# Expert weights streamed in twelve slots of 1792 columns, and expert features taken in two halves of four 448-column chunks

**Trace summary.** The page is one execution under the profiler, slowest core; times in us unless marked ns, Lnnn a source line. Parts: engine busy times, 40 slices in busy tenths (PEclk is TensorE's granted clock), DMA queues, the critical chain, the costliest instruction groups (busy, mean ns, idle before and its releaser), DMA issues.

```text
span 2138.6 us, 79758 instructions
## 1 busy us (share of the span) xinstructions
PE 1919.6 (90%) x37566; PEld 1625.6 (76%) x37566; DVE 541.2 (25%) x1076; ACT 348.6 (16%) x632; POOL 44.9 (2%) x58
## 2 busy tenths in 40 slices
PE   8999988999999999879888888988889888889887
PEld 6877967999977789668767767677777677677775
DVE  7384454455344745420000000000000000000011
ACT  2233212434212142111010010000100100100001
POOL 0000000000000000000000000000000000000000
PEclk9999999999999999979999999999999999999999
DMA  8421034445333300527888988978888888889883
GB/s 325 127 82 61 3 120 189 150 166 178 138 118 101 109 34 3 203 104 286 308 322 299 336 310 303 336 285 306 309 302 334 292 304 317 313 325 345 338 305 121
DMA packets 70356, 476.17 MB, mean 223 GB/s; under 512 B 8976, under 2 KB 11184, under 8 KB 14808
## 3 DMA queue, kind: packets, MB, share of 16 engines
q1 hardware_dynamic: 65312, 451.27, 56.8%
q0 software_dynamic: 4416, 18.65, 2.8%
q10 hardware_dynamic: 304, 1.08, 0.1%
HBM read 462.87 MB, written 10.25 MB: 221 GB/s over the span
## 4 chain that ended last, share of the span: by engine, by line
PE 47%; issue 7%; DVE 0%; DMA 0%; ACT 0%; DVEq 0%
PE bank L456 46%; PE bank L1269 1%; PE bank L1177 0%; PE bank L1188 0%; DMA arena<-tokens_dram,token_i 0%; DVE arena L1714 0%; DVE x L2329 0%; DVE rstd L1712 0%; ACT arena L1317 0%; ACT rstd L1317 0%; DVEq L141 0%; DVE arena L2385 0%
## 5 line engine op out<-in xcount | busy, mean ns | idle before, releaser
L456 PE MATMUL bank<-ring,arena 128*32 128x128 f32 (+2 forms) x27040 | 980.0, 302 | 151.2 <-issue 150.0
L456 PEld LDWEIGHTS bank<-ring,arena 128*32 128x32 f32 (+1 forms) x27040 | 811.0, 113 | 297.2 <-issue 201.7
L456 PE MATMUL bank<-arena,ring 128*128 128x280 f32 (+2 forms) x1856 | 432.7, 395 | 18.7 <-DVE arena L1941 7.8
L456 PEld LDWEIGHTS bank<-arena,ring 128*128 128x128 f32 (+1 forms) x1856 | 339.8, 192 | 97.8 <-issue 22.1
L1317 ACT ACTIVATE arena<-bank 128x384 f32<-128x384 f32 (+11 forms) x367 | 155.7, 454 | 1403.4 <-PE bank L456 1272.1
L2338 DVE TENSOR_TENSOR arena<-arena,bank 128x384 f32<-128x384 f32 x56 | 31.0, 554 | 1013.0 <-PE bank L456 1013.0
L456 PE MATMUL bank<-arena 64*64 64x64 f32 (+17 forms) x4688 | 161.2, 235 | 12.3 <-ACT arena L1317 5.4
L456 PEld LDWEIGHTS bank<-arena 64*64 64x64 f32 (+8 forms) x4688 | 137.3, 132 | 35.4 <-issue 23.1
L456 PE MATMUL bank<-h_hi,fw_hi 128*128 128x280 f32 x352 | 104.1, 296 | 5.1 <-DVE h_lo L2214 5.1
L456 PE MATMUL bank<-h_lo,fw_hi 128*128 128x280 f32 x352 | 103.6, 294 | 0.0
L456 PE MATMUL bank<-h_hi,w_lo 128*128 128x280 f32 x352 | 103.4, 294 | 0.0
(11 more groups left out here) (248 smaller groups left out, 941.1 us busy)
## 6 DMA issues: line engine op xcount, KB each, us to landing
ring<-wstream_dram SPq DMA_DIRECT2D x427, 1024.0 KB, 5.6
parts_dram<-zeros_dram POOLq DMA_DIRECT2D x1, 2112.0 KB, 14.0
s<-s_dram POOLq DMA_DIRECT2D x2, 1024.0 KB, 13.8
o_rw_dram<-s POOLq DMA_DIRECT2D x2, 1024.0 KB, 12.5
arena<-parts_dram POOLq DMA_DIRECT2D x2, 1024.0 KB, 11.0
x<-x_dram SPq DMA_DIRECT2D x2, 560.0 KB, 4.7
y_dram<-arena SPq DMA_DIRECT2D x4, 264.0 KB, 2.2
arena<-s_b_dram POOLq DMA_DIRECT2D x2, 512.0 KB, 6.5
```

The source lines that it names most:

```text
L456: return nc.tensor.matmul(out, lhsT, rhs, start=start, stop=stop, **k)
```

**Timings so far.**

| What | Before |
|---|---|
| median of three runs | 2148.05 us |
| profiled execution, its own time | 2140.49 us |
| span of the profile | 2138.6 us |
| TensorE matmul busy | 1919.6 us (90%), x37566 |
| TensorE weight load busy | 1625.6 us (76%) |
| VectorE / ScalarE busy | 541.2 us / 348.6 us |
| granted TensorE clock, mean | 0.958 |
| expert stage, 1100 to 2000 us, per 100 us: TensorE busy | 82.30 to 89.12 us |
| the same: share of the DMA engines | 0.79 to 0.92 |
| the same: GB/s | 294 to 351 |
| the same: granted clock | 0.93 to 0.98 |

**Task.**

```python
def swiglu(h, w1, w3, w2):
    return (jax.nn.silu(h @ w1) * (h @ w3)) @ w2

def moe_ffn(h, w_router, w1, w3, w2):
    logits = (h @ w_router).astype(jnp.float32)
    top_v, top_i = lax.top_k(logits, TOP_K)
    gates = jax.nn.softmax(top_v, axis=-1)
    combine = jnp.sum(jax.nn.one_hot(top_i, N_EXPERTS, dtype=jnp.float32) * gates[..., None], axis=-2)
    ...
    for e in range(N_EXPERTS):
        out = out + combine[..., e:e + 1] * swiglu(h, w1[e], w3[e], w2[e])
    return out
```

**Patch.** The features of an expert are taken in two halves of 1792 instead of seven groups of 512. A product with w1 or w3 now has 448 moving columns (one of four chunks of a half) and fills a bank of its own for each group of 32 tokens, so that w1 takes three banks and w3 three. SiLU, the multiplication and the copies of the transposed activation work on one token group at a time (128 x 448). Each half is transposed in 3 and 4 blocks of 128 for each token group; the w2 products, still of 256 moving columns, all follow the two halves. The rows of w2 are arranged to match, which is done on the host. The expert weights become a stream of their own in slots of 128 x 1792 (896 KiB), 48 to an expert; eight of the twelve slots lie in the room of the old ring and four in other parts of the SBUF arena. The bytes of the weights are the same. The small list products write to bank 7 behind the w2 results, their result is copied to SBUF once, the row number is computed in one instruction and some semaphores are merged.

```diff
-FW = 512
-NG = DE // FW
 CAP = 96
 GT = 32
 NJ = CAP // GT
-WC = FW // 4
+NQ = P // GT
+SG = 2
+WC = DE // SG // NQ
+NB = DE // NQ // P
+SB = (3, 4)
+DQ = D // NQ
...
-S_EXPERT = 6 * NG
-assert S_DENSE % RING == 0 and S_EXPERT % RING == 0
+ESLOT = NQ * WC
+IN_RING = RING * SLOT // ESLOT
+ERING = 12
+BESIDE = (6720, 23872, 25664, 27456)
+S_UP, S_DOWN = 2 * SG * DC, DE * D // P // ESLOT
+S_EXPERT = S_UP + S_DOWN
+assert S_DENSE % RING == 0 and S_EXPERT % ERING == 0 and S_DOWN * ESLOT * P == DE * D
...
-def expert_slots():
-
-    order = []
-    for g in range(NG):
-        order += [("w1", g, 0), ("w1", g, 1), ("w3", g, 0), ("w3", g, 1)]
-        if g >= 2:
-            order += [("w2", g - 2, 0), ("w2", g - 2, 1)]
-    return order + [("w2", g, i) for g in (NG - 2, NG - 1) for i in range(2)]
-
-
-ORDER = expert_slots()
-SLOT_OF = {k: n for n, k in enumerate(ORDER)}
-assert len(ORDER) == S_EXPERT
-
-
-TURN = {SLOT_OF["w3", g, 1] + 2: g for g in range(NG)}
-TURN_SEL, LIST, TURN_GATHERED = 10, 14, SLOT_OF["w3", NG - 1, 1]
-COMBINE = {28 + i: (2 * i, 2 * i + 1) for i in range(4)}
-
-
-LAST_BANKS = ((0, 1, 6, 7), (2, 3, 4, 5))
+def up_slot(s, kind, q):
+    return (2 * s + kind) * DC + q
+
+
+def down_at(c, q):
+    b = NQ * c + q
+    n = ESLOT // DQ
+    return S_UP + b // n, b % n * DQ
+
+
+LIST = up_slot(0, 1, 4)
+TURN_0 = up_slot(1, 0, 2)
+TURN_1, TURN_SEL, TURN_GATHERED = 6, 8, 12
+COMBINE = {16 + i: (2 * i, 2 * i + 1) for i in range(4)}
+
+
+LISTED = DQ
+LAST_BANKS = ((3, 4, 5, 0), (1, 2, 6, 7))
...
+        rooms = ring.rearrange("p r n -> p (r n)")
+
+        def eslot(n):
+            n %= ERING
+            return rooms[:, n * ESLOT:n * ESLOT + ESLOT] if n < IN_RING else ar(BESIDE[n - IN_RING], ESLOT)
...
+            for s in range(ERING):
+                sp.wait_ge(S["weights_used"], S_DENSE - RING + (min(s + 1, IN_RING) * ESLOT - 1) // SLOT + 1)
+                sp.dma_start(eslot(s), a["estream"][s]).then_inc(eslot_in[s], 16)
+            with sp.Fori(1, E * S_EXPERT // ERING) as r:
+                for s in range(ERING):
+                    sp.wait_ge(S["weights_used"], r * ERING + (S_DENSE + s - ERING + 1))
+                    sp.dma_start(eslot(s), a["estream"][bass.ds(r * ERING + s, 1)].rearrange("o p n -> (o p) n"))\
+                        .then_inc(eslot_in[s], 16)
...
+            def expert_arrived(i, n):
+                pe.wait_ge(eslot_in[n % ERING], (i * (S_EXPERT // ERING) + (n // ERING + 1)) * 16 + eslot_from[n % ERING])
+
+            def up_products(i, s, kind, q):
+
+                n = up_slot(s, kind, q)
+                expert_arrived(i, n)
+                w = eslot(n).rearrange("p (k m) -> p k m", k=NQ)
+                for j in range(NJ):
+                    for k in range(NQ):
+                        last = mm(pools[NJ * kind + j][quarter(k), 0:WC], he[:, q, quarter(j)], w[:, k, :], q == 0, q == DC - 1)
+                last.then_inc(S["weights_used"], 1)
+
+            def turn_act(i, s):
+
+                pe.wait_ge(S["eup_act"], i * (SG * NJ) + (s + 1) * NJ)
+                b0 = SB[0] * s
+                for j in range(NJ):
+                    for b in range(SB[s]):
+                        last = nc.tensor.transpose(pools[NJ * (1 - s) + j][:, b * P:(b + 1) * P], act_e[:, j, (b0 + b) * P:(b0 + b + 1) * P],
+                                                   ident[:])
+                    last.then_inc(S["et_ps"], 1)
+
+            def down_products(i, c):
+
+                b, part = c // NQ, c % NQ
+                if c == 0:
+                    pe.wait_ge(S["y_row_out"], i + 1)
+                if c == NQ * SB[0]:
+                    pe.wait_ge(S["et_out"], i * (SG * NJ) + SG * NJ)
+                for q in (0, NQ - 1):
+                    if down_at(c, q)[1] == 0 or q and down_at(c, q)[1] < q * DQ:
+                        expert_arrived(i, down_at(c, q)[0])
+                for t in range(NJ):
+                    for q in range(NQ):
+                        n, at_ = down_at(c, q)
+                        last = mm(pools[6 + t // 2][quarter(q), t % 2 * DQ:t % 2 * DQ + DQ], at[:, b, t, quarter(part)],
+                                  eslot(n)[:, at_:at_ + DQ], c == 0 and t != 1, c == NB * NQ - 1, skip_group_check=True)
+                if any(down_at(c, q)[1] + DQ == ESLOT for q in range(NQ)):
+                    last.then_inc(S["weights_used"], 1)
+
             def expert(i, last_of=None):
 
-                for n, (kind, g, part) in enumerate(ORDER):
-                    pe.wait_ge(slot_in[n % RING], (i * (S_EXPERT // RING) + (S_DENSE // RING + n // RING + 1)) * 16)
-                    if n == 0:
-                        pe.wait_ge(S["he_out"], i * 2 + 2)
-                    if kind == "w1" and part == 0:
-
-                        pe.wait_ge(S["eup_silu"], i * NG + (g + 1))
-                    if kind == "w3" and part == 0:
-
-                        pe.wait_ge(S["eup_act"], i * NG + (g + 1))
-                    if kind != "w2":
-                        w = slot(n).rearrange("p (k m) -> p k m", k=4)
-                        for c in range(4):
-                            q = 4 * part + c
-                            for j in range(NJ):
-                                for k in range(4):
-                                    last = mm(pools[0 if kind == "w1" else 1][quarter(k), j * WC:(j + 1) * WC], he[:, q, quarter(j)],
-                                              w[:, c, k * WC:(k + 1) * WC], q == 0 and j == 0, q == DC - 1, skip_group_check=True)
-                    else:
-                        if part == 0:
-                            pe.wait_ge(S["et_out"], i * NG + (g + 1))
-                            if g == 0:
-                                pe.wait_ge(S["y_row_out"], i + 1)
-                        w = slot(n).rearrange("p (j m) -> p j m", j=2)
-                        for j in range(2):
-                            b = 2 * part + j
-                            for t in range(NJ):
-                                for k in range(4):
-                                    last = mm(pools[4 + t // 2][quarter(k), t % 2 * 256:t % 2 * 256 + 256], at[:, g % 2, t, quarter(b)],
-                                              w[:, j, k * 256:(k + 1) * 256], g == 0 and b == 0 and t != 1, g == NG - 1 and b == 3,
-                                              skip_group_check=True)
-                    last.then_inc(S["weights_used"], 1)
-                    if n in TURN:
-                        gt = TURN[n]
-                        pe.wait_ge(S["eup_act"], i * NG + (gt + 2))
-                        if gt:
-                            pe.wait_ge(S["et_out"], i * NG + gt)
-                        for t in range(NJ):
-                            last = nc.tensor.transpose(pools[2][:, t * P:(t + 1) * P], act_e[:, t * P:(t + 1) * P], ident[:])
-                        last.then_inc(S["et_ps"], 1)
+                pe.wait_ge(S["he_out"], i * 2 + 2)
+                for s in range(SG):
+                    for kind in range(2):
+                        if s:
+                            if kind == 0:
+                                pe.wait_ge(S["eup_silu"], i * (SG * NJ) + NJ)
+                            else:
+                                pe.wait_ge(S["et_out"], i * (SG * NJ) + NJ)
+                        for q in range(DC):
+                            up_products(i, s, kind, q)
+                            n = up_slot(s, kind, q)
+                            if n == LIST and last_of is None:
+                                list_slots(i + 1)
+                            if n == TURN_0:
+                                turn_act(i, 0)
+                for c in range(NB * NQ):
+                    down_products(i, c)
+                    if c == TURN_1:
+                        turn_act(i, 1)
                     if last_of is None:
-                        if n == LIST:
-                            list_slots(i + 1)
-                        if n == TURN_GATHERED:
+                        if c == TURN_GATHERED:
                             turn_gathered(i + 1)
                     else:
-                        if n == TURN_SEL:
+                        if c == TURN_SEL:
                             turn_sel(last_of)
-                        for c in COMBINE.get(n, ()):
-                            if n == 28:
-                                pe.wait_ge(S["sel_out"], last_of * NJ + NJ)
-                            combine_parts(last_of, c)
+                        if c == min(COMBINE):
+                            pe.wait_ge(S["sel_out"], last_of * NJ + NJ)
+                        for n in COMBINE.get(c, ()):
+                            combine_parts(last_of, n)
...
-            def silu_out(i, g):
-                used(i, SLOT_OF["w1", g, 1] + 1)
-                ac.wait_ge(S["eup_act"], i * NG + (g + 1))
-                fn(sil_e, pools[0][:, 0:NJ * WC], ACT.Silu).then_inc(S["eup_silu"], 1)
-
-            def turned_out(i, g):
```

(161 more changed lines are left out.)

17 lines of the change are left out of this document (7 added, 10 removed).

**Predicted.** TensorE was to bound an expert at about 142 - 14 - 4 = 124 us, weights close behind at 118; 123 was taken. Saving 8 x 19 = 152 us, less a little for a ramp, gave 2000 us, range 1965 to 2050.

**Outcome.** New time over old: 0.9003, so faster.

The kernel after the change takes 1935.47 us (median of 4 runs, 1933.85 to 1936.51) beside 2147.47 us for the kernel before on the same chip: a ratio of 0.9003, 95% interval 0.8964 to 0.9042. That is 212 us less, outside the predicted range on the fast side.

What follows compares the result with a forecast made beforehand.

Steps and rivals of the forecast that it cites:

- late instruction blocks: Expert stage: TensorE's idle pieces after runs of 127 and 128 matmuls, 136.0 us of 1000, were put down to instructions arriving late.
- 8 x 19 us: Expert stage: total saving over eight experts, 152 us, less a little for a ramp at the end.
- 14 us of waits: Within each expert: most waits for instructions should go, some 14 us an expert.
- 4 us of columns: TensorE's work in each expert: 2688 products of 128 columns, 77.7 us, become 768 of 448, 74 us.
- 123 us: Time taken for one expert after the change, with TensorE alone needing about 124 us or a little less.
- 142 us: Time of one expert before the change: 44.04 MB of weights at the stage's 310 GB/s.
- The slack for the weights: Expert weights come close behind TensorE: 118 us an expert at 374 GB/s, a few more for gathers and instructions.
- The twelve slots: Expert weight buffers: 11 MB instead of 7.3 should smooth TensorE and weights against each other; no separate size given.
- The rival: Expert stage: idle pieces are late weights, memory gives only 310 GB/s, time stays near 2150 us; within 1% had 0.03.
- The wait at an expert's start: Where the loop jumps back at an expert's start: the long wait, 4.78 us, was to stay.

**Why the prediction was right in its cause and wrong in its size.**

**The cause holds.** The prediction said that TensorE's idle pieces, after runs of 127 and 128 matmuls, were late instruction blocks, and that fewer and longer products would remove them; it forecast 2000 us, 1965 to 2050. The kernel took 1935.47 us. Main cause of the gain: an expert has 1440 matmul instructions instead of 3360, so a block of 256 instructions (128 matmuls and their loads) lasts about 12 us instead of 3.7 in the w1 and w3 products, and is there in time. With all else of the change kept and the 448-column products cut into pieces of 112 (3744 instructions an expert, neighbours still on different quarters of the array), the kernel took 2242.85 us, against 1935.47 for the change and about 2150 before it; with pieces of 224 it took 1967.88 us. TensorE's idle time from 1000 to 1800 us was 24.6 us with 448 columns, 37.9 with 224, 152.2 with 112, and 108.7 in the kernel before with 128. What counts is how fast the instructions are used up: with 112 columns but four neighbours on one quarter, which slowed a product from 25.5 to 55.3 ns, it was 18.4 us.

**A block every 5 us.** The kernel before fetched 160 instruction packets in 800 us and the one with 112 columns 162: one in 5.0 and one in 4.9 us, in two kernels with different slots and order. That is what the supply gave beside the weights, averaged over this stage. It is not a fixed interval: where two waits stand one block apart, the second ended 4.2 to 5.9 us after the first in the kernel before, and 3.7 to 7.3 us in the one with 112 columns (waits over 0.7 us). The kernel with 224 columns asked for one in 6.2 us (128 packets) and got nearly all in time; the change asks for one in 8.5 us (94). The Trainium skill (Runtime: NRT & Kernel Launch, "Instruction fetch mechanics") says that an engine's instructions are refilled in blocks of 16 KiB, 256 instructions, and that crossing a block is mostly hidden. The size agrees (2.62 MB in 160 packets is 16.4 KB each); that it is hidden does not hold for this kernel before the change, where TensorE lost about 15 us an expert to it, nor for the 112-column one.

**The size was too small.** The prediction took 8 x 19 us; the measured gain is 26.4 us an expert. The step that failed is the size of TensorE's saving: the prediction had 14 us of waits and 4 us of columns, 18 us in all, and set 123 us for an expert of the kernel after, where it took 119.3. Measured are 16.1 us of waits and 10.3 us of busy time. In its terms:

- The expert before was taken as 142 us, from its weights' bytes over 310 GB/s. That rate counts gathers and instruction packets too; the weights' queue alone moved 242.41 MB in 800 us, 303 GB/s, which gives 145 us. The distances between expert starts in the timeline (1106.93, 1250.84, 1395.90, 1543.92, 1689.64 us) give 145.7 us. That is 3.7 of the 7.4 us missing between 19 and 26.4; the other 3.7 us are the 119.3 us after against 123.
- The waits to be saved were taken as 14 us. Idle time fell from 19.8 us an expert (108.7 x 145.7 / 800) to 3.7 (24.6 x 119.3 / 800), which is 16.1 us. Busy time fell by another 10.3 us (125.3 us in 145 before, 115.0 in 119 after), where only the 4 us of the columns were counted. The columns themselves were right: 28.9 ns x 2688 is 77.7 us, and 94.9 ns x 768 is 72.9 us, 4.8 us less.
- The other 5.5 us of busy time can be divided only by estimate; no run isolates the parts. A matmul of 128 columns counts as busy for 0.281 us on average though the next may start 0.03 us after it, so each wait hides up to 0.25 us in the busy time, at most some 3 us for 12 waits an expert. The granted clock was lower in some experts of before: at 0.99, 0.97 and 0.93 they took 143.9, 145.1 and 148.0 us with one set of instructions. Busy time at 0.99 was 123.0 us against 125.3 in the mean of four, so some 2.3 us are the clock's; it is 0.99 in each of three experts after. And the transposes of the activation, in two groups of 9 and 12 where there were seven of 3, took 2.7 us an expert instead of 3.9.

**The slack for the weights was not needed.** The prediction left room because an expert's 44.04 MB at 374 GB/s would take 118 us. After the change the transfers ran at 392 GB/s at full share (112 us), and TensorE stood idle nowhere in the stage but at the experts' starts. The DMA engines were then busy 0.98 of the time, so a much faster TensorE would meet them next; no run shows that.

**The twelve slots brought nothing.** The prediction expected them to smooth the two against each other. With eight slots the kernel took 1934.88 us.

**The rival fell.** It said that the idle pieces were late weights and that memory gave no more than 310 GB/s. The kernel before with half of every expert weight transfer left out (2051.01 us in one run) kept waits that end 1.19 to 1.87 us after an instruction packet (60.3 us of 800, against 108.7), and the change itself moves 379 GB/s in the stage.

**The wait at an expert's start stayed,** as predicted: 3.43 to 4.83 us at the six jumps back of the loop, with an instruction packet landing 1.7 us before the end of the one of 4.41 us. It mostly costs more than itself. Behind that one, 192 products took 19.94 us against 18.22 in the middle of the expert, and the windows of the kernel after show why (us; TensorE busy, weight loads, VectorE, ScalarE, GpSimd, granted clock, DMA share, GB/s):

```profile
1196.00:1200.00 4.00, 4.00 (x84) 2.37 (x77) 0.00 (x0) 0.00 (x0) 0.00 (x0) 1.00 0.98 373
1205.00:1207.00 2.00, 2.00 (x16) 0.72 (x20) 0.00 (x0) 0.00 (x0) 0.97 (x1) 0.62 0.95 392
1207.00:1209.00 2.00, 2.00 (x20) 0.52 (x15) 0.00 (x0) 0.00 (x0) 0.00 (x0) 0.53 0.33 122
1209.00:1211.00 2.00, 2.00 (x28) 0.78 (x24) 0.69 (x4) 0.00 (x0) 0.00 (x0) 1.00 0.28 74
1211.00:1220.00 9.00, 9.00 (x104) 3.24 (x96) 0.35 (x3) 0.00 (x0) 0.00 (x0) 1.00 0.97 355
```

After 4.41 us without work TensorE runs near the lower of its two clock levels (1.2 of 2.4 GHz, granted 0.62 and 0.53) for about 4 us, and the 1.7 us are the price. It is not paid each time: four of the six starts cost 1.7 us, one 2.6 us (20.77 us for the 192 products), and the one behind a wait of 3.72 us nothing (18.25 us, granted 1.00), though another with a shorter wait, 3.43 us, paid. What decides it is open.

**What to carry to other kernels.**

Count the instructions of an engine against time as you count bytes: here TensorE was given 256 instructions about every 5 us on average beside the weight stream. By that average 128 matmuls have to last longer than 5 us, 39 ns each, or the engine waits. This is an estimate; measured are 28.9 ns, where it waited often, and 48.3 ns, where it hardly did. Idle pieces put down to nothing the profile knows, which stand after a fixed number of instructions and not where buffers end, point to this, and the landing times of the instruction packets settle it. Wider moving operands (448 instead of 128 columns) cured it but for the start of an expert; 224 nearly did, and deeper weight buffers were not part of the cure.

**What the runs showed that I had not expected.**

- With 32-column products on four quarters of the array, it matters which quarter the next product in the stream goes to. Four neighbours of 112 columns on one quarter took 55.3 ns each; the same products with the quarters in turn ran at 25.5 ns (128 in 3.27 us), and the kernel took 2242.85 instead of 2644.82 us in spite of many more waits. With two neighbours of 224 columns on one quarter no such loss is seen: 321 products in 15.51 us, 48.3 ns each, about half of what 448 columns take (94.9 ns).
- An instruction packet took 0.94, 0.95 and 0.96 us (medians) with the DMA engines busy 0.84, 0.98 and 0.54 of the time: in the kernel before, in the kernel after, and with half of the weight traffic left out, where the waits within an expert fell from 15.6 to 6.3 us. Most of the time goes before the packet starts: after a wait within an expert the next one started a median of 1.40 us after TensorE had gone on. What it waits for there, and how the weight traffic lengthens it, was not seen and stays open.
